# Column sums of the modulation vectors: 32 columns of ones in four column tiles, a diagonal picked on VectorE, and the gate bias in the first sum

## The chip, the cores and the metric

The kernel runs on one core of a Trainium2 chip. The metric is the time of one execution on the device in microseconds (us). The engines are PE (TensorE), DVE (VectorE), ACT (ScalarE), POOL (GpSimd) and SP (SyncE), which issues most of the DMAs. A name with q (SPq, ACTq) is an engine's instruction queue.

## The reference, cut to what matters

Two layers, each with a mixer (layer 0: convolution and latent attention; layer 1: retention) and a mixture of 32 experts. Each of the four sublayers starts from three vectors of 1024 values that depend on `c` alone:

```python
def adaln(c, w, b):
    m = jax.nn.silu(c) @ w + b              # (1, 1024) @ (1024, 3072)
    shift, scale, gate = jnp.split(m, 3, axis=-1)
    return shift, scale, gate

shift, scale, gate = adaln(c, ada_mix_w[l], ada_mix_b[l])
h = x * (1.0 + scale) + shift
y = mixer(h)                                # or hier_moe(h)
x = layer_norm(ALPHA * x + (1.0 + gate) * y, g, b)
```

All of it is float32, with 256 tokens. The weights of the experts, 2 x 32 x 3 MB, are read once in each execution.

## The kernel before, in words

The product `silu(c) @ w` is cut into twelve thirds: m = 3s for the shift of sublayer s, 3s + 1 for its scale, 3s + 2 for its gate. Each third has eight blocks of weights, 128 rows x 1024 columns (n = 8m + k), that SP loads into a ring of four places (two for m of 8 and more). A block is multiplied by the 128 values of `c_silu` of its rows and added to an accumulator of 128 x 1024, two of which take turns (`ada_acc`). That is `ada_sum`: L1345 for the first block of a third, L1348 for the others, in order, on DVE. Seven of the blocks between n = 26 and 47 (the list `SHARED`) are scaled by ACT (L799) and added by POOL (L1901). What is left to do for a third is to sum the accumulator over its 128 partitions.

`third(m, bank)` on PE (L887 to L900) does this sum. For a shift or a scale it makes eight matmuls of one column: the weights are every eighth column of the accumulator, the moving operand is one column of ones, and the result is already laid out as 128 partitions x 8 (value 8p + k stands in partition p, column k). For a gate the ones are the weights, the accumulator moves, 512 columns at a time, and all partitions get the same sum; a second matmul with one row of ones adds the bias, which lies in row 0 of `gates`. On DVE, `third(m, bank)` then adds the bias and, for the scale of s > 0, folds in gain and bias of the previous layer norm (L1364 to L1366); for a gate it adds 1 (L1370). A float32 matmul stands in the trace as two records.

Each engine works through its own program in order, and what it waits for are counters. Around the twelve calls that order is:

- Start: DVE sums thirds 0 and 1 while their blocks arrive, then waits for all small loads (`small_ld`), which ACT issued; PE sums both thirds; DVE (L1378) and ACT (L660) make `hT`, the modulated and transposed input; PE projects it (L1059).
- Attention heads 0 to 7: PE runs scores (L1121, L1122), transposes (L1141), heads (L1145 to L1147) and in between the convolution's matmuls (L1067); DVE does softmax shifts, the convolution and the `ada_sum` calls of three blocks for each head, in its program order. PE calls `third(2)` after head 2, `third(3)` after head 5.
- Out projection: PE turns the heads' output (L1159), calls `third(4)`, multiplies (L1170, 32 records for each half of the tokens) and calls `third(5)` between the halves. The fourth k-step onward needs DVE's copy of the turned output (L1714). DVE calls `third(5)`, sums blocks 56 to 59, does `residual(0, 0)`, sums 60 to 63, does `residual(0, 1)` and the two `normal` (L1411).
- Then PE calls `third(6)` and `third(7)`, turns x (L910) and does the router (L926). DVE calls them behind its `h_banks(1)` and ahead of its part of the router (L1426).
- Experts: in each layer 48 chunks of 2 MB stream into seven places; a chunk is loaded when the one in its place has been used (L981, L1008). PE gathers tokens with L947.
- Retention: 12 column blocks c in two parts each, every part as three products of high and low halves (L1233 to L1235) that ACT (L813) and DVE (L1310) split; POOL does the rotations (L1318 to L1324), which PE turns (L1195). PE calls `third(8)` at c = 4 and `third(9)` at c = 7. After the output projection come `third(10)`, `third(11)`, the turn of x and the router of layer 1.

Of the kernel before, what the change touches and what calls it, by code (L numbers as in the profile page):

```python
# [19 lines left out]
ALU = mybir.AluOpType  # L20
# [8 lines left out]
P = 128  # L29
# [57 lines left out]
C_INVR = C_INVM + ROPE // 2  # L87
C_N = C_INVR + DK // 2

# [8 lines left out]
def shape_constants():  # L98
# [9 lines left out]
    t[:, C_SLOT:C_SLOT + SLOTS] = np.arange(SLOTS)  # L108
    t[:, C_EXP:C_EXP + EXPERTS] = np.arange(EXPERTS)
    for at, dim in ((C_INVM, ROPE), (C_INVR, DK)):  # L110
        inv = np.float32(10000.0) ** (-np.arange(0, dim, 2, dtype=np.float32) / np.float32(dim))
        t[:, at:at + dim // 2] = inv
# [42 lines left out]
def build(nc, a, out):  # L155
    ctx = ExitStack()
    with ctx:
        def sb(name, shape, dt=F32):
            return ctx.enter_context(nc.sbuf_tensor(name, shape, dt))
# [38 lines left out]
        trig_r = sb("trig_r", [P, 2, TT, DK // 2])  # L198
        shift_add = sb("shift_add", [P, KD])
        stats = sb("stats", [P, TT, 2, 6])  # L200
        mv = sb("mv", [P, TT, 2])
# [25 lines left out]
        small_ld = sem("small_ld")  # L227
        pos_rows = sem("pos_rows")
        columns_ps = sem("columns_ps")
        columns_sb = sem("columns_sb")  # L230
# [414 lines left out]
        def _(act):  # L645
# [83 lines left out]
            for s in range(SUBLAYERS):  # L729
                act.dma_start(bias_c[:, s, :, :],  # L730
                             ada_b[s][0:2 * D].rearrange("(u p k) -> p u k", u=2, k=KD)).then_inc(small_ld, 16)

                act.dma_start(gates[0:1, s, :], ada_b[s][2 * D:3 * D].unsqueeze(0)).then_inc(small_ld, 16)
                for u, src in enumerate((lng_d[s], lnb_d[s])):
                    act.dma_start(ln_c[:, s, u, :], src.rearrange("(p k) -> p k", k=KD)).then_inc(small_ld, 16)


# [148 lines left out]
        def _(pe):  # L886
            def third(m, bank):  # L887

                acc, s = ada_acc(m), m // 3
                pe.wait_ge(ada_used, KD * (m + 1))  # L890
                if m % 3 < 2:
                    part = acc.rearrange("q (p k) -> q k p", k=KD)
                    for k in range(KD):
                        ins = pe.matmul(PS[:, bank, k:k + 1], part[:, k, :], ones[:, 0:1], start=True, stop=True)  # L894
                else:
                    for h in range(2):
                        cut = slice(HALF * h, HALF * (h + 1))
                        pe.matmul(PS[:, bank + h, :], ones, acc[:, cut], start=True, stop=False)
                        ins = pe.matmul(PS[:, bank + h, :], ones[0:1, :], gates[0:1, s, cut], start=False, stop=True)
                ins.then_inc(third_ps, 1)  # L900
# [428 lines left out]
        def _(dve):  # L1329
            ch = Chain(dve, dve_chain)  # L1330

            def ada_sum(n):
# [7 lines left out]
                if k == 0:  # L1340
                    if n - 1 in SHARED:
                        dve.wait_ge(ada_used, n)
                    if m >= 2:
                        dve.wait_ge(third_ps, m - 1)
                    dve.tensor_scalar(acc, ada_buf(n), c_silu[:, 0:1], None, ALU.mult).then_inc(ada_used, 1)  # L1345
                else:
# [3 lines left out]
            def third(m, bank):  # L1350


                s, u = m // 3, m % 3
                dve.wait_ge(third_ps, m + 1)
                if u == 0:
                    dve.tensor_tensor(mod_c[:, s, 0, :], PS[:, bank, 0:KD], bias_c[:, s, 0, :], ALU.add).then_inc(third_ready, 1)
                elif u == 1:
                    shift, scale = mod_c[:, s, 0, :], mod_c[:, s, 1, :]
                    ins = dve.scalar_tensor_tensor(scale, PS[:, bank, 0:KD], 1.0, bias_c[:, s, 1, :], ALU.add, ALU.add)
                    if s:  # L1360
# [492 lines left out]
        def _(pool):  # L1853
# [41 lines left out]


            for i, n in enumerate(SHARED):
                acc = ada_acc(n // KD)
# [35 lines left out]
```

## Time and profile before

| what | value |
|---|---|
| time, median of 3 runs | 983.26 us (981.71 to 983.58) |
| time of the profiled execution | 984.04 us |
| span of its instructions | 982.3 us |
| PE busy | 743.9 us (76%) |
| DVE busy | 450.2 us (46%) |
| ACT busy | 233.8 us (24%) |
| POOL busy | 139.0 us (14%) |
| mean granted clock of PE | 0.879 |
| DMA, mean over the span | 313 GB/s |

The span is the time from the first to the last instruction. The granted clock is 1.00 at 2.4 GHz and 0.50 at 1.2 GHz; a value between them is a mean over time at both. Times in a timeline are counted from the start of the span. The busy shares are averages over stages with different limits.

### The profile page before, as it was taken

The page shows a single profiled execution, that of the slowest core. Times are in us where ns is not written, and L with a number is a line of the kernel's source. Part 1 is how long each engine was busy: PE and PEld are TensorE (multiplying, and loading weights), DVE is VectorE, ACT ScalarE, POOL GpSimd, SP SyncE. Part 2 cuts the span into 40 slices and gives each one's busy share as a digit, 9 for nine tenths or more (in the row PEclk, how much of TensorE's full clock was granted, in tenths as well). Part 3 has the DMA queues.
Part 4 walks back from the last instruction along what each step waited for, and adds up shares of the span by engine and source line. Part 5 has one row for each costly group of instructions (what it writes and reads, how often), then busy time and mean ns, then how long its engine had stood idle before and what let it go on. Part 6 is the DMA issues. An engine that isn't in the chain of part 4 may idle for free.

```text
span 982.3 us, 12274 instructions
## 1 busy us (share of the span) xinstructions
PE 743.9 (76%) x5176; PEld 477.9 (49%) x5176; DVE 450.2 (46%) x732; ACT 233.8 (24%) x415; POOL 139.0 (14%) x69
## 2 busy tenths in 40 slices
PE   3599999938777667763897999989928776677763
PEld 2377684625333323321776788868616333233320
DVE  5748666880222012117586875885681220122116
ACT  0024240223111101103323334554033111011101
POOL 0000130060000000017477500000060000000003
PEclk9999799869989888987897999999768887789877
DMA  9979476977999999996484686756525999999992
GB/s 336 363 284 328 152 261 245 381 284 292 408 409 409 409 409 409 409 406 215 160 315 171 232 315 221 282 224 265 223 119 229 409 409 408 410 408 409 409 408 99
DMA packets 93794, 307.74 MB, mean 313 GB/s; under 512 B 10629, under 2 KB 11686, under 8 KB 93610
## 3 DMA queue, kind: packets, MB, share of 16 engines
q1 hardware_dynamic: 91424, 306.84, 81.4%
q8 instruction: 42, 0.69, 0.3%
q10 hardware_dynamic: 2314, 0.10, 0.1%
q14 instruction: 14, 0.11, 0.0%
HBM read 305.87 MB, written 1.05 MB: 312 GB/s over the span
## 4 chain that ended last, share of the span: by engine, by line
PE 44%; DMA 38%; DVE 9%; ACT 3%; POOL 2%; SPq 2%; issue 2%; DVEq 0%; ACTq 0%; POOLq 0%
DMA W<-in_moe_w_up 23%; DMA M<-in_moe_w_up 5%; DMA W<-in_moe_w_gate 5%; PE PS L981 5%; PE PS L1233 4%; PE PS L1234 4%; PE PS L1235 4%; PE PS L1067 4%; PE PS L1170 3%; PE PS L894 3%; DMA W<-in_moe_w_down 2%; DMA M<-in_ada_mix_w 2%; PE PS L947 2%; SPq L494 2%; PE PS L1289 2%
## 5 line engine op out<-in xcount | busy, mean ns | idle before, releaser
L981 PE MATMUL PS<-W,M 128*32 128x256 f32 x1792 | 141.1, 473 | 106.9 <-DMA W<-in_moe_w_gate 53.3
L1536 DVE TENSOR_TENSOR M<-M,PS 128x256 f32<-128x256 f32 x16 | 9.7, 607 | 327.9 <-ACT M L696 327.9
L981 PEld LDWEIGHTS PS<-W,M 128*32 128x32 f32 x1792 | 66.6, 133 | 183.7 <-issue 65.9
L1233 PE MATMUL PS<-w_hi,h_hi 128*128 128x512 f32 x192 | 79.0, 411 | 6.6 <-DVE h_lo L1743 3.7
L1310 DVE TENSOR_TENSOR w_lo<-W,w_hi 128x2048 fp32r<-128x2048 f32 x25 | 63.1, 2524 | 41.8 <-ACT w_hi L813 41.8
L1234 PE MATMUL PS<-w_lo,h_hi 128*128 128x512 f32 x192 | 77.8, 405 | 0.0
L1235 PE MATMUL PS<-w_hi,h_lo 128*128 128x512 f32 x192 | 77.3, 403 | 0.0
L813 ACT ACTIVATE w_hi<-W 128x2048 fp32r<-128x2048 f32 x27 | 51.6, 1915 | 94.5 <-PE PS L1235 94.0
L1881 POOL TENSOR_TENSOR M<-M,gates 128x512 f32<-128x512 f32 x8 | 10.6, 1328 | 441.9 <-DVE M L1515 441.9
L1348 DVE SCALAR_TENSOR_TENSOR M<-M,c_silu 128x1024 f32<-128x1024 f32 x49 | 62.9, 1283 | 14.9 <-DMA M<-in_ada_mix_w 10.7
L696 ACT ACTIVATE M<-PS 128x256 f32<-128x256 f32 x16 | 6.1, 384 | 266.9 <-PE PS L981 266.9
L959 PE MATMUL PS<-M 128*128 128x512 f32 x128 | 62.1, 605 | 2.7 <-DVE M L1525 2.3
L947 PE MATMUL PS<-M 128*128 128x128 bf16 x768 | 51.3, 233 | 12.2 <-DVE M L1504 12.2
L947 PEld LDWEIGHTS PS<-M 128*128 128x128 bf16 x768 | 48.5, 105 | 20.0 <-DVE M L1504 12.5
L689 ACT ACTIVATE M<-PS,mod_c 128x128 f32<-128x128 f32 x128 | 46.6, 467 | 41.7 <-PE PS L947 41.7
L1008 PE MATMUL PS<-W,M 128*32 128x512 f32 x448 | 51.7, 596 | 2.7 <-DVE M L1539 1.8
L1864 POOL TENSOR_TENSOR x<-x,ln_g 128x1024 f32<-128x1024 f32 x6 | 15.1, 2510 | 227.2 <-DVE M L1429 167.4
L1067 PE MATMUL PS<-hT,W 128*128 128x256 f32 x192 | 47.0, 395 | 0.0
L1233 PEld LDWEIGHTS PS<-w_hi,h_hi 128*128 128x128 f32 x192 | 37.8, 197 | 16.4 <-issue 4.6
L1348 DVE SCALAR_TENSOR_TENSOR hT<-W,c_silu,hT 128x1024 f32<-128x1024 f32 x28 | 43.5, 1554 | 2.0 <-DMA W<-in_ada_ffn_w 0.8
L1235 PEld LDWEIGHTS PS<-w_hi,h_lo 128*128 128x128 f32 x192 | 37.9, 197 | 8.4
L1234 PEld LDWEIGHTS PS<-w_lo,h_hi 128*128 128x128 f32 x192 | 37.9, 198 | 7.8
(270 smaller groups left out, 1112.5 us busy)
## 6 DMA issues: line engine op xcount, KB each, us to landing
W<-in_moe_w_gate SPq DMA_DIRECT2D x28, 2048.0 KB, 23.9
W<-in_moe_w_up SPq DMA_DIRECT2D x28, 2048.0 KB, 23.8
W<-in_moe_w_down SPq DMA_DIRECT2D x28, 2048.0 KB, 23.8
W<-in_ret_w_in SPq DMA_DIRECT2D x24, 1024.0 KB, 6.3
M<-in_ada_mix_w SPq DMA_DIRECT2D x40, 512.0 KB, 5.1
M<-in_ada_ffn_w SPq DMA_DIRECT2D x24, 512.0 KB, 4.9
W<-in_ada_ffn_w SPq DMA_DIRECT2D x24, 512.0 KB, 4.3
M<-in_moe_w_gate SPq DMA_DIRECT2D x4, 2048.0 KB, 24.2
```

The source lines that it names most:

```text
L689: ins = act.activation(xselT[:, k, :], PS[:, GATH[g], P * (k % 4):P * (k % 4) + P], ACT.Identity, bias=mod_c[:, 2 * l + 1, 0, k:k + 1], sc ...
L813: act.activation(w_hi[n % 2][:, :], raw, ACT.Copy).then_inc(w_hi_ready, 1)
L947: ins = pe.matmul(o, x_parts[j][:, t, k, :], sel[b][:, t].rearrange("p e s -> p (e s)"), start=(t + j == 0), stop=(t + j == TT + 1))
L959: pe.matmul(PS[:, SCAT[t], :], turn[b][:, 2 * P + P * t:2 * P + P * (t + 1)], y_sb[:, HALF * h:HALF * (h + 1)], start=True, stop=True).the ...
L981: ins = pe.matmul(PS[SLOTS * e:SLOTS * (e + 1), GU, FE * u:FE * (u + 1)], xselT[:, k, SLOTS * e:SLOTS * (e + 1)], w[:, e, FE * kk:FE * (kk ...
L1008: ins = pe.matmul(PS[SLOTS * e:SLOTS * (e + 1), DOWN[h], :], turn[b][:, P * k + SLOTS * e:P * k + SLOTS * (e + 1)], w[:, e, HALF * h:HALF ...
L1067: ins = pe.matmul(PS[:, bank, 256 * half:256 * half + 256], w_conv[j][:, k, P * c:P * (c + 1)], hT[:, k, :], start=(k == 0), stop=(k == KD ...
L1233: pe.matmul(PS[:, n % 4, :], h_hi[:, tok], hi[:, k, :], start=(kk == 0), stop=False)
L1234: pe.matmul(PS[:, n % 4, :], h_hi[:, tok], lo[:, k, :], start=False, stop=False)
L1235: ins = pe.matmul(PS[:, n % 4, :], h_lo[:, tok], hi[:, k, :], start=False, stop=(kk == KD - 1))
L1310: eng.tensor_tensor(w_lo[n % 2][:, :], part_raw(n)[0], w_hi[n % 2][:, :].bitcast(F32), ALU.subtract)\
L1348: dve.scalar_tensor_tensor(acc, ada_buf(n), c_silu[:, k:k + 1], acc, ALU.mult, ALU.add).then_inc(ada_used, 1)
```

## The change

For a shift or a scale, PE now makes four matmuls of 256 columns. The weights are 32 columns of ones, the moving operand is a quarter of the accumulator, and each goes to its own 32 partitions of one bank. All 32 rows of a quarter are then the same sums, of which partition 32j + r needs columns 8r to 8r + 7 of quarter j. DVE multiplies the bank by a repeated 32 x 32 identity (a new part of the table of constants), reduces the 32 products to one and adds the bias. For a gate, the block k = 0 is now summed together with `gates[:, s]`, all of whose rows but row 0 are set to zero by POOL, so the two matmuls with one row are gone. ACT issues the four loads of the gate biases behind all its other small loads, after that memset.

```diff
-C_N = C_INVR + DK // 2
+C_DIAG = C_INVR + DK // 2
+C_N = C_DIAG + 32
...
+    t[:, C_DIAG:C_DIAG + 32] = np.tile(np.eye(32), (P // 32, 1))
...
-                act.dma_start(gates[0:1, s, :], ada_b[s][2 * D:3 * D].unsqueeze(0)).then_inc(small_ld, 16)
                 for u, src in enumerate((lng_d[s], lnb_d[s])):
                     act.dma_start(ln_c[:, s, u, :], src.rearrange("(p k) -> p k", k=KD)).then_inc(small_ld, 16)
+            act.wait_ge(zeroed, 1)
+            for s in range(SUBLAYERS):
+                act.dma_start(gates[0:1, s, :], ada_b[s][2 * D:3 * D].unsqueeze(0)).then_inc(small_ld, 16)
...
                 if m % 3 < 2:
-                    part = acc.rearrange("q (p k) -> q k p", k=KD)
-                    for k in range(KD):
-                        ins = pe.matmul(PS[:, bank, k:k + 1], part[:, k, :], ones[:, 0:1], start=True, stop=True)
+                    for j in range(4):
+                        ins = pe.matmul(PS[32 * j:32 * (j + 1), bank, 0:256], ones[:, 0:32], acc[:, 256 * j:256 * (j + 1)],
+                                        start=True, stop=True)
                 else:
                     for h in range(2):
                         cut = slice(HALF * h, HALF * (h + 1))
-                        pe.matmul(PS[:, bank + h, :], ones, acc[:, cut], start=True, stop=False)
-                        ins = pe.matmul(PS[:, bank + h, :], ones[0:1, :], gates[0:1, s, cut], start=False, stop=True)
+                        ins = pe.matmul(PS[:, bank + h, :], ones, acc[:, cut], start=True, stop=True)
...
-                    dve.tensor_scalar(acc, ada_buf(n), c_silu[:, 0:1], None, ALU.mult).then_inc(ada_used, 1)
+                    if m % 3 == 2:
+                        ins = dve.scalar_tensor_tensor(acc, ada_buf(n), c_silu[:, 0:1], gates[:, m // 3, :], ALU.mult, ALU.add)
+                    else:
+                        ins = dve.tensor_scalar(acc, ada_buf(n), c_silu[:, 0:1], None, ALU.mult)
+                    ins.then_inc(ada_used, 1)
...
+                if u < 2:
+                    made = 2 * (2 * s + u)
+                    picked = W[:, 12032:12288] if m < 4 else M[:, 0:256] if m in (6, 7) else ada_acc(m)[:, 0:256]
+                    dve.tensor_tensor(picked.rearrange("p (r k) -> p r k", k=KD),
+                                      PS[:, bank, 0:256].rearrange("p (r k) -> p r k", k=KD),
+                                      cst[:, C_DIAG:C_DIAG + 32].unsqueeze(2).broadcast_to((P, 32, KD)), ALU.mult)\
+                       .then_inc(column_made, 1)
+                    dve.wait_ge(column_made, made + 1)
+                    dve.tensor_reduce(column[:, :], picked.rearrange("p (r k) -> p k r", k=KD), AX.X, ALU.add)\
+                       .then_inc(column_made, 1)
+                    dve.wait_ge(column_made, made + 2)
...
+            pool.memset(gates[:, :, :], 0.0).then_inc(zeroed, 1)
```

## Rows read from the trace of the kernel before

**Rows 1.** Chain of waits of the span, in order of time: start, us, what.
```profile
33.45 3.98 PE PS L894 x16
...
39.74 14.33 PE PS L1059 x32
...
181.31 7.37 PE PS L894 x32
...
253.06 23.62 DMA W<-in_moe_w_up
```
**Rows 2.** Prices, from the same chain: chunks of the experts, and the gather.
```profile
246.04 1.93 PE PS L981 x32
247.97 2.79 PE PS L947 x48
...
400.96 3.48 PE PS L981 x32
```
**Rows 3.** Prices, from the timeline: two DVE operations on 128x256, and from the page DVE's block sum.
```profile
116.28 0.42 DVE L1672 TENSOR_TENSOR M<-M,PS 128x256 f32<-128x256 f32 x1 [3.50 <-PE PS L1067]
...
121.41 0.41 DVE L1693 TENSOR_REDUCE M<-W 128x1 f32<-128x256 f32 x1
...
L1348 DVE SCALAR_TENSOR_TENSOR M<-M,c_silu 128x1024 f32<-128x1024 f32 x49 | 62.9, 1283 | 14.9 <-DMA M<-in_ada_mix_w 10.7
```
**Rows 4.** Timeline of the start.
```profile
15.22 0.47 ACTq L735 DMA_DIRECT2D ln_c<-in_ln_ffn_b  x1
...
37.45 0.17 DVE L1359 SCALAR_TENSOR_TENSOR mod_c<-PS,bias_c 128x8 f32<-128x8 f32 x1 [3.86 <-PE PS L894]
...
39.74 8.74 PE L1059 MATMUL PS<-W,hT 128*128 128x416 f32 x16 [2.03 <-DVE hT L1378]
```
**Rows 5.** Chain of waits, heads.
```profile
101.51 1.81 PE PS L898 x2
103.33 2.00 PE PS L899 x2
...
114.51 1.73 PE PS L1067 x8
...
127.44 3.75 PE PS L894 x16
```
**Rows 6.** Busy time by stretch; behind POOL: granted clock, DMA share, GB/s.
```profile
101.00:114.00 13.00, 13.00 (x23) 6.10 (x23) 7.95 (x13) 0.52 (x2) 1.09 (x1) 0.50 0.55 181
131.00:135.00 4.00, 4.00 (x13) 3.38 (x14) 2.23 (x7) 1.15 (x1) 0.75 (x1) 0.58 0.98 360
584.00:588.00 4.00, 4.00 (x16) 3.25 (x15) 3.84 (x8) 0.00 (x0) 0.00 (x0) 0.62 0.71 252
```
**Rows 7.** Timeline: POOL's sum of block 41, DVE from the out projection on.
```profile
134.25 2.35 POOL L1901 TENSOR_TENSOR M<-M 128x1024 f32<-128x1024 f32 x1 [5.55 <-ACT M L799]
...
145.59 1.41 DVE L1714 COPY M<-PS 128x256 f32<-128x256 f32 x4
...
167.42 1.29 DVE L1370 TENSOR_SCALAR gates<-PS 128x512 f32<-128x512 f32 x2 [7.05 <-PE PS L899]
...
187.66 0.80 DVE L1411 TENSOR_SCALAR x<-x,mv,rstd 128x1024 f32<-128x1024 f32 x1
...
195.28 3.94 DVE L1426 TENSOR_TENSOR M<-x,M 128x1024 f32<-128x1024 f32 x2 [1.25 <-ACT M L675]
```
**Rows 8.** Timeline of POOL, and chain of waits, in retention.
```profile
552.48 1.29 POOL L1324 TENSOR_TENSOR M<-W 128x512 f32<-128x512 f32 x1
...
556.54 1.75 PE PS L1195 x16
580.10 3.58 PE PS L894 x16
```
**Rows 9.** Timeline behind the output projection of retention.
```profile
703.47 0.81 DVE L1411 TENSOR_SCALAR x<-x,mv,rstd 128x1024 f32<-128x1024 f32 x1 [0.27 <-ACT rstd L669]
...
710.83 1.93 ACT L660 ACTIVATE hT<-PS,mod_c 128x256 f32<-128x256 f32 x4 [7.39 <-PE PS L910]
```

More of the change, by code:

```diff
@@ L199, in build @@
         shift_add = sb("shift_add", [P, KD])
+        column = sb("column", [P, KD])
         stats = sb("stats", [P, TT, 2, 6])
@@ L228, in build @@
         pos_rows = sem("pos_rows")
+        zeroed = sem("zeroed")
+        column_made = sem("column_made")
         columns_ps = sem("columns_ps")
@@ L887, in third @@
             def third(m, bank):
-                acc, s = ada_acc(m), m // 3
+                acc = ada_acc(m)
                 pe.wait_ge(ada_used, KD * (m + 1))
                 if m % 3 < 2:
-                    part = acc.rearrange("q (p k) -> q k p", k=KD)
-                    for k in range(KD):
-                        ins = pe.matmul(PS[:, bank, k:k + 1], part[:, k, :], ones[:, 0:1], start=True, stop=True)
+                    for j in range(4):
+                        ins = pe.matmul(PS[32 * j:32 * (j + 1), bank, 0:256], ones[:, 0:32], acc[:, 256 * j:256 * (j + 1)],
+                                        start=True, stop=True)
                 else:
@@ L1354, in third @@
                 dve.wait_ge(third_ps, m + 1)
+                if u < 2:
[9 more added lines that the diff above has]
+                    dve.wait_ge(column_made, made + 2)
                 if u == 0:
-                    dve.tensor_tensor(mod_c[:, s, 0, :], PS[:, bank, 0:KD], bias_c[:, s, 0, :], ALU.add).then_inc(third_ready, 1)
+                    dve.tensor_tensor(mod_c[:, s, 0, :], column[:, :], bias_c[:, s, 0, :], ALU.add).then_inc(third_ready, 1)
                 elif u == 1:
                     shift, scale = mod_c[:, s, 0, :], mod_c[:, s, 1, :]
-                    ins = dve.scalar_tensor_tensor(scale, PS[:, bank, 0:KD], 1.0, bias_c[:, s, 1, :], ALU.add, ALU.add)
+                    ins = dve.scalar_tensor_tensor(scale, column[:, :], 1.0, bias_c[:, s, 1, :], ALU.add, ALU.add)
                     if s:
```

## The prediction

> **What bounds the kernel now.** I read the chain of waits first. Look there for which of the lines of `third` stand in it, and what follows each. L894 stands in it with seven of its eight thirds: m = 1 at 33.45, m = 3 at 127.44 and m = 4 like it, m = 6 and 7 together at 181.31, m = 9 at 580.10 and m = 10 like it [rows 1, 5, 8]. One such third costs 3.6 to 4.0 us for eight columns, at either clock. The gate's pairs L898 and L899 stand in it four times, once for each gate [rows 5]. Between a router and the end of its experts DMA waits of some 24 us fill the chain, each behind 2 us of matmuls [rows 1, 2]: there the stream of chunks decides, and as it starts when the router is done, everything saved ahead of it moves it whole. The table of stretches is next, for the granted clock: it is at half behind L894, and during L898 and L899 when PE came out of a pause [rows 6]. Last comes DVE's timeline around each site, for what is late next.
>
> **Prices.** The new sum is a step of four 128x32 tiles of 256 columns. L981 does four such steps in 32 records: 1.93 us at full clock, 3.48 at half [rows 2], so one costs 0.48 or 0.87 us, in place of 3.6 to 4.0. On DVE, a product out of PSUM takes 0.42 us and a reduction of 256 elements 0.41 [rows 3]; with 0.03 us between dependent operations each shift or scale pays 0.9 us more. The broadcast operand and the stride of eight elements have no row of their own. I bound each operation below by 0.17 us, the 128x8 operation [rows 4], and above by 1.28, which a block sum of 1024 columns takes [rows 3], and take the rows of the same size. L899 goes entirely.
>
> What speaks against column tiles: the chain goes from 32-column tiles (L981) straight to full tiles (L947), 246.04 + 1.93 = 247.97, without a gap [rows 2]. By the Trainium skill, "TensorEngine Tiling (Array Packing)", section Key Properties, changing the tiling mode drains the engine. The row shows no drain over and above what L981's own records hold; by the page alone I would estimate some tenths of a microsecond for the sixteen changes that the eight sums bring, by the row nothing.
>
> **Site by site** (m is the third; a site's gain is how much earlier the chain runs behind it).
>
> m = 0, 1. PE gets third 1 at 33.45; the add that ends it starts at 37.45 and ends at 37.62 [rows 1, 4]. PE comes from a pause, so 0.87 us and a short end. DVE does third 0 meanwhile, 0.17 + 0.9, until 34.6, then third 1 until 35.65. Gain 1.95. Then the projection: its first 16 records take 8.74 us, all 32 take 14.33, so the last 16 take 5.6 [rows 1, 4]; 3.1 us are lost, which is about 6 us at half speed from the start of the dense run. That moves along, so I count neither gain nor loss.
>
> m = 2. PE at 101.5: L898 and L899, 1.81 + 3 x 2.00 = 7.8 us, with the clock at 0.50 until 114 [rows 5, 6]. The two L899 are 4.0 us. Besides, the clock may come back sooner, since what then runs is dense, as at 39.74. The work from 101.51 to 114.51 + 1.73 = 116.24 is about 6.2 us at full speed: 1.73 for L898, twice 1.73 for L1067, 1.0 for the scores and transposes between. With 6 us at half speed first it ends at 110.7, a gain of 5.5; if the clock stays at half until 114 as before, this work ends at 113.9, a gain of 2.3. I take 5.0, near the first.
>
> m = 3, 4, 5. PE alone would give: m = 3, 3.75 - 0.48 = 3.3, and the half clock behind it [rows 5, 6], 4 x 0.42 = 1.7; m = 4 the like, 3.2 and 1.5; m = 5 two L899 at full clock, 2.1. Sum 11.8. But DVE and POOL have their own chain of block sums. POOL ends block 41 at 136.6, having waited for ACT's scaling and its load, which do not come sooner by m = 3. Then two sums at 1.3 [rows 3], POOL 2.35, two sums, 1.41 of copies, some 9.1 in all, so DVE's copy of the turned heads is done at 145.7, against 145.59 + 1.41 = 147.0 before [rows 7]: 1.3 sooner. The next eight sums follow behind that, and before they ended 7.05 us ahead of the gate's add at 167.42. So DVE can take that add 1.3 + 7.05 = 8.3 us sooner and no more. I take 8.3. The 0.9 of m = 3 and m = 4 are inside it.
>
> m = 6, 7. Here 7.37 us of PE go, yet the gain is 0.2: PE ends them at 181.31 + 7.37 = 188.68, and the turn of x needs DVE's `normal`, which ends at 187.66 + 0.80 = 188.46 [rows 1, 7]. DVE, busy without a pause since the gate's add, is what is late next. It does thirds 6 and 7 behind `h_banks`, where they now cost 1.8 us more, and the wait for ACT that follows covers 1.25 [rows 7]: a loss of 0.5. Together -0.3.
>
> m = 8. PE gives two L899 at full clock, 2.1, and 1.7 of a half clock behind them (a stretch like those of [rows 6]). What is late next is POOL's rotation, which ends at 552.48 + 1.29 = 553.8; PE turns its result at 556.54 [rows 8]. So at most 2.8; I take 2.7.
>
> m = 9. 3.58 - 0.48 = 3.1, and the stretch of 0.62 behind it, 4 x 0.38 = 1.5, with half a microsecond ahead of that stretch [rows 6, 8]. ACT and DVE split the parts that follow while PE is at the part ahead of them, and I see no wait of PE for them there. Gain 5.1.
>
> m = 10, 11. PE would give 3.1 + 4.0 and more. Late next is the second `normal`, 703.47 + 0.81 = 704.3. Behind it DVE does third 10, four operations like [rows 4]'s, 0.8 us before and 1.7 now, so scale and shift are ready at 706.0, and ACT starts `hT` there instead of at 710.83 [rows 9]. Gain 4.8; the sums of DVE's third 11 and `h_banks` fit in.
>
> Covered: the first block of a gate goes from about 0.8 us (L1411 is of its kind [rows 7]) to 1.28 [rows 3], four times, beside loads or PE's matmuls; uncovered it would be 0.5 each. POOL's memset has 4096 columns; at POOL's 2.35 us for 1024 [rows 7] it ends near 10 us. ACT's last small load is issued at 15.22 [rows 4], so the wait holds nothing up, and no one asks for them before third 1 at 33.4. The larger table adds 16 KB.
>
> The sum: 1.95 + 5.0 + 8.3 - 0.3 + 2.7 + 5.1 + 4.8 = 27.6 us. The span goes from 982.3 to 954.7; with the 1.7 us around it (984.04 - 982.3) 956.4, and as the profiled execution lies 0.8 above the median of the runs, 955.7.
>
> The granted clock falls to 0.50 behind L894 and behind L899 though PE is busy all the while (3.38 us of weight loads in the 4 us at 0.58) [rows 6]. In the Trainium skill, "TensorE: Matmul & The Clock Gate", Part 1, the half clock is the default state and the engine's activity releases it. The rows agree as far as they show it at full speed only ahead of such stretches and some time behind them. By the rule too much pausing brings the half clock back, which speaks for the first rival below, as the new kernel has pauses where L894 was; by the rows alone the clock stays up at m = 3, 4, 8 and 9, where full-size matmuls stand on both sides.
>
> **The rivals.**
> 1. The clock does not change its ways: it stays at half at m = 2, and falls around the new short sums as well, since PE now pauses or changes tiles. For it: its phases have a pause in them anyhow. Against: the half clock follows L894 and L899, not L1067. Then m = 2 gives 2.3 to 4, m = 9 3.1, m = 8 2.1, m = 3 to 5 stay near 8: with the rest as above 22.7 us, 960.6.
> 2. The block sums set more: loads of 0.5 MB that come late hold DVE and POOL through the heads (POOL waited 5.55 us at block 41 [rows 7]). Then m = 2 is worth 2.5 and m = 3 to 5 are worth 5, a sum of 21.8: 961.5. Against: the loads are asked for when sums are done, so they come sooner too.
> 3. They set less: loads arrive early and PE gets its 11.8, and m = 2 gives 5.5: 31.6 us, 951.7.
> 4. The four tiles run one after another, not beside each other: 1.9 us a third in place of 0.48. At m = 1 and 9 that is 1.4 us each or more, at m = 3 and 4 partly inside what DVE takes anyhow, in all 3 to 6 us: 959 to 962. L981's rows speak against it.
> 5. Slower than before: the bias loads of the gates, now behind POOL's memset, end later than 33.4, and `small_ld` holds PE and DVE. Each microsecond beyond costs one. To eat 27.6 us it would have to end at 61, a memset of 15 ns a column, six times POOL's 2.3 ns. Then 984 and more.
>
> **How the numbers follow.** Forecast (with 951.5 to 959.5 as its own range) 0.64; rival 1 0.13, rival 2 0.12, rival 3 0.05, rival 4 0.02, rival 5 0.02, and 0.02 for savings that are hidden altogether. Range 951.5 to 963.5: below it only a part of rival 3, above it rival 5 and mixtures of 1 and 2. Faster by over 0.2% (2 us, what a measurement of this kernel can tell from no change) 0.96, within it 0.02, slower 0.02.
>
> **What would show it.** L894 as 64 records of 128x32 tiles, 0.5 to 1 us for each eight; no L899. `mod_c` of third 1 at about 35.7. The clock at 1.00 behind m = 3, 4, 8 and 9, and sooner back than 12 us at m = 2. The gate's add of m = 5 some 15 us sooner, behind DVE and not PE; PE idle for 3 to 5 us ahead of the turns of x. The first chunk wait 15 us sooner, the router of layer 1 some 28. The prediction is wrong if the clock falls all the same, if the pause of PE at 136 to 146 is much longer or missing, or if DVE's product and reduction take over 0.6 us each.

## The result and the profile after

The changed kernel takes 959.3 us (957.83 to 960.79, 4 runs) against 982.88 (981.71 to 983.58, 4 runs): a ratio of 0.976, 95% interval 0.974 to 0.979. It is 23.6 us faster. Forecast were 955.7, with a range of 951.5 to 963.5, so direction and range hold. The profiled execution took 960.79, its span 958.9 against 982.3: 23.4 us where the sum of the prediction said 27.6. Three of its seven terms were far off, m = 2 by 4.1 us too small and m = 3 to 5 and m = 8 by 4.4 and 3.5 too large, so they partly cancel.

The line numbers of after: L899 is the new sum in column tiles, L904 the sum of a gate, L1367 the product with the diagonal, L1372 the reduction, L1390 a gate's add, L1357 a block sum, L1064 the projection, L1072 the convolution, L1315 `w_lo`, L1323 to L1329 POOL's rotation, L1200 the turn of its result. First the chain of waits of after (start, us, what), where L894 stood seven times and the gate's pairs four times before [rows 1, 5]:

```profile
38.02 13.20 PE PS L1064 x32
...
115.51 7.43 DMA M<-in_ada_ffn_w
143.31 5.90 DMA M<-in_ada_mix_w
150.54 5.13 DMA M<-in_ada_mix_w
180.73 3.84 DVE M L1446 x2
...
237.30 23.71 DMA W<-in_moe_w_up
...
536.04 3.28 POOL M L1329
539.36 3.15 PE PS L1200 x16
```

No sum over partitions is among its long pieces any more. Where they stood are now loads of modulation weights (115 to 155), DVE, and POOL's last operation with the turn that waits for it. The experts wait for their chunks as before, 23.7 us at a time [rows 1].

The two new DVE operations and the new sum, from their lines in after (ns min/median/max, first and last start, form) and one sum in PE's timeline:

```profile
L899 PE MATMUL PS<-M,cst x48: 379/517/636, 20.3 to 169.0; 128*32 128x256 f32 x48
L1372 DVE TENSOR_REDUCE column<-M x3: 609/610/616, 137.7 to 179.3; 128x8 f32<-128x256 f32 x3
...
118.40 0.64 PE L899 MATMUL PS<-M,cst 128*32 128x256 f32 x8
118.97 0.49 PE L1126 MATMUL PS<-W 96*128 96x128 f32 x2
```

A third is eight records now; from the first of them to the next instruction pass 0.57 us, where 0.48 were forecast and 3.6 to 4.0 stood before. The four tiles run beside each other, so rival 4 is out. The Trainium skill, "TensorEngine Tiling (Array Packing)", Key Properties, says that a change of tiling mode drains the engine. If the 0.09 us over the forecast are that drain, it costs a tenth of a microsecond a sum; no run here separates it. The product takes 0.42 us, as forecast, the reduction 0.61, not 0.41.

A table of the profiled executions shows where the time went. A site's gain is how much earlier the chain runs behind it, as in the prediction; the marks are start times.

| Up to | before | after | gain here | forecast |
|---|---|---|---|---|
| m = 0, 1: first matmul of the projection | 39.74 | 38.02 | 1.7 | 1.95 |
| projection and heads 0 to 2: matmuls of head 2's output | 100.09 | 97.40 | 1.0 | 0 |
| m = 2: the same of head 3 | 116.07 | 104.33 | 9.1 | 5.0 |
| m = 3, 4, 5: the gate's add | 167.42 | 151.82 | 3.9 | 8.3 |
| m = 6, 7: DVE's first operation of the router | 195.28 | 180.64 | -1.0 | -0.3 |
| router and experts of layer 0: POOL's rotation | 497.09 | 480.52 | 1.9 | 0 |
| m = 8: end of the turn of the heads | 558.29 | 542.51 | -0.8 | 2.7 |
| m = 9: ACT's last split in the retention's parts | 642.08 | 622.24 | 4.1 | 5.1 |
| output projection: second `normal` | 703.47 | 685.72 | -2.1 | 0 |
| m = 10, 11: DVE's first operation of the router | 714.72 | 692.33 | 4.6 | 4.8 |
| experts of layer 1: last operation | 977.92 | 954.54 | 1.0 | 0 |

The forecast sites come to 21.6 us in place of 27.6, and the others add 1.8.

### The profile page after: what moved, and what is told of

Read it like the earlier page. It is cut to its first block, busy times and chain, and to the rows that moved or that the text cites. A ratio compares the mean times of both kernels' runs of the same rounds, so it can differ in the third digit from the quotient of the medians.

```text
span 958.9 us, 12131 instructions
## 1 busy us (share of the span) xinstructions
PE 699.5 (73%) x5096; PEld 438.8 (46%) x5096; DVE 464.7 (48%) x748; ACT 233.8 (24%) x415; POOL 144.1 (15%) x70
## 4 chain that ended last, share of the span: by engine, by line
DMA 43%; PE 26%; DVE 17%; POOL 6%; issue 3%; ACT 3%; SPq 1%; DVEq 0%; ACTq 0%; POOLq 0%
DMA W<-in_moe_w_up 18%; DMA W<-in_moe_w_gate 10%; DMA M<-in_moe_w_up 5%; DMA W<-in_moe_w_down 5%; DMA M<-in_ada_mix_w 4%; PE PS L986 4%; DVE M L1357 3%; PE PS L1238 3%; PE PS L1239 3%; PE PS L1240 3%; PE PS L952 2%; PE PS L1294 1%; PE PS L1296 1%; PE PS L1295 1%; DVE M L1548 1%
## 5 line engine op out<-in xcount | busy, mean ns | idle before, releaser
L1238 PE MATMUL PS<-w_hi,h_hi 128*128 128x512 f32 x192 | 76.6, 399 | 7.2 <-DVE h_lo L1763 3.7
L1315 DVE TENSOR_TENSOR w_lo<-W,w_hi 128x2048 fp32r<-128x2048 f32 x25 | 63.7, 2549 | 35.2 <-ACT w_hi L819 35.2
L1239 PE MATMUL PS<-w_lo,h_hi 128*128 128x512 f32 x192 | 75.7, 394 | 0.0
L1357 DVE SCALAR_TENSOR_TENSOR M<-M,c_silu 128x1024 f32<-128x1024 f32 x49 | 62.9, 1283 | 16.0 <-DMA M<-in_ada_mix_w 12.1
L952 PE MATMUL PS<-M 128*128 128x128 bf16 x768 | 49.2, 228 | 12.2 <-DVE M L1524 12.2
L694 ACT ACTIVATE M<-PS,mod_c 128x128 f32<-128x128 f32 x128 | 46.6, 469 | 39.7 <-PE PS L952 39.7
L952 PEld LDWEIGHTS PS<-M 128*128 128x128 bf16 x768 | 46.4, 103 | 19.2 <-DVE M L1524 12.5
L1884 POOL TENSOR_TENSOR x<-x,ln_g 128x1024 f32<-128x1024 f32 x6 | 15.1, 2513 | 216.5 <-DVE M L1449 159.4
L1072 PE MATMUL PS<-hT,W 128*128 128x256 f32 x192 | 45.9, 388 | 0.0
L1357 DVE SCALAR_TENSOR_TENSOR hT<-W,c_silu,hT 128x1024 f32<-128x1024 f32 x28 | 44.6, 1593 | 1.3 <-DMA W<-in_ada_mix_w 0.5
L709 ACT ACTIVATE M<-PS 128x512 f32<-128x512 f32 x32 | 19.1, 597 | 91.2 <-PE PS L1013 91.2
```

The lines of the kernel that those rows point to most:

```text
L694: ins = act.activation(xselT[:, k, :], PS[:, GATH[g], P * (k % 4):P * (k % 4) + P], ACT.Identity, bias=mod_c[:, 2 * l + 1, 0, k:k + 1], sc ...
L952: ins = pe.matmul(o, x_parts[j][:, t, k, :], sel[b][:, t].rearrange("p e s -> p (e s)"), start=(t + j == 0), stop=(t + j == TT + 1))
L1072: ins = pe.matmul(PS[:, bank, 256 * half:256 * half + 256], w_conv[j][:, k, P * c:P * (c + 1)], hT[:, k, :], start=(k == 0), stop=(k == KD ...
L1238: pe.matmul(PS[:, n % 4, :], h_hi[:, tok], hi[:, k, :], start=(kk == 0), stop=False)
L1239: pe.matmul(PS[:, n % 4, :], h_hi[:, tok], lo[:, k, :], start=False, stop=False)
L1315: eng.tensor_tensor(w_lo[n % 2][:, :], part_raw(n)[0], w_hi[n % 2][:, :].bitcast(F32), ALU.subtract)\
```

## The experiments

All times below are medians; the ratio is to runs of the kernel before beside them, whose medians there were 977 to 981 us (983 beside after). So kernels are compared by their ratios, after's is 0.976, and differences of 1 or 2 us between medians say nothing. The profiled execution is one of the runs and can lie at either end of them.

**The two parts alone.** `e1_bias_only` keeps only the bias in the first block sum:

```diff
-                    for j in range(4):
-                        ins = pe.matmul(PS[32 * j:32 * (j + 1), bank, 0:256], ones[:, 0:32], acc[:, 256 * j:256 * (j + 1)],
-                                        start=True, stop=True)
+                    part = acc.rearrange("q (p k) -> q k p", k=KD)
+                    for k in range(KD):
+                        ins = pe.matmul(PS[:, bank, k:k + 1], part[:, k, :], ones[:, 0:1], start=True, stop=True)
```

> Of the change only the second part: the gate bias goes into the first block sum, the K=1 matmuls are gone; shift and scale are summed by the one-column matmuls of before. My theory now: the K=1 matmuls cost 4.0 us at m=2 and 4.0 at m=11 (four at 1.0 at half clock, two pairs), 2.1 at m=5, where the gate's add waited 7 us for PE, and nothing at m=8, where POOL's rotation beside a busy DVE takes back what PE saves; with 1 us of clock at m=2 about 11 us, 972. The prediction's terms would give 2.1 more at m=8: 970. Rival: the gain of m=2 (9.2 us in the full change) is all in this part, as the clock doesn't fall: then the end of head 3's convolution comes 9 us sooner here too, and the time is 967 to 968.

`e2_tiles_only` keeps only the column tiles:

```diff
-                        ins = pe.matmul(PS[:, bank + h, :], ones, acc[:, cut], start=True, stop=True)
+                        pe.matmul(PS[:, bank + h, :], ones, acc[:, cut], start=True, stop=False)
+                        ins = pe.matmul(PS[:, bank + h, :], ones[0:1, :], gates[0:1, m // 3, cut], start=False, stop=True)
```

> Of the change only the first part: shift and scale by 32 columns of ones in four tiles and the diagonal; the gate bias stays with its K=1 matmuls, and the small loads as before. My theory: 2.8 us up to the projection (m=0, 1), nothing at m=2, 6 to 8 at m=3 to 5, -1 at m=6 and 7, nothing at m=8, 3 to 4 at m=9, 3.1 at m=10: 14 to 17 us, 966 to 969. With e1's 11 that is 25 to 28 against the 23.4 of both, as at m=10 and 11 the two parts hide behind the same wait for DVE (7.1 singly, 4.7 together). Rival: the clock's gain at m=2 belongs to this part (fewer half-clock stretches before it): then the four gate matmuls at m=2 run at full clock here too, and it is 5 us more, 961 to 964.

Measured: 970.8 us (ratio 0.991, 0.986 to 0.996) and 965.0 (0.986, 0.982 to 0.990). By medians the two gain 10.6 and 16.5 us, 27.1 in all, against 23.6 together; by the ratios they gain 0.9 and 1.4%, 2.3% in all, against 2.4%. So the times alone don't show an overlap. The profiled executions do: they gain 15.1 and 19.1 us of span, 34.2 in all, against 23.4. Their marks say where. m = 2 gives 9.1 us in after, 7.4 in e1 (99.61 to 108.22, 8.6 us long, where before it was 16.0) and 0.2 in e2 (97.55 to 113.38). So what m = 2 gives belongs to the bias, which was e1's rival (its time of 967 to 968 did not come, though); e2's rival falls. m = 3 to 5 give 6.7 us in e2 and 0.6 in e1, but only 3.9 in after. Behind the second `normal`, either part alone gives what after has, 6.0 in e1 and 5.2 in e2 against 5.6: there each part hides the other. PE's timeline at m = 2 (start, us, engine, line, form, count, idle before). In e2:

```profile
97.55 0.69 PE L1149 MATMUL PS<-W,M 128*128 128x64 f32 x2 [2.32 <-ACT M L792]
...
98.88 2.02 PE L902 MATMUL PS<-M,cst 128*128 128x512 f32 x2
100.83 2.07 PE L903 MATMUL PS<-gates,cst 1*128 1x512 f32 x2
102.83 2.08 PE L902 MATMUL PS<-M,cst 128*128 128x512 f32 x2
104.84 2.07 PE L903 MATMUL PS<-gates,cst 1*128 1x512 f32 x2
106.84 0.80 PE L1125 MATMUL PS<-W 96*128 96x128 f32 x2
```

In e1:

```profile
100.33 2.82 PE L904 MATMUL PS<-M,cst 128*128 128x512 f32 x4
102.95 0.63 PE L1126 MATMUL PS<-W 96*128 96x128 f32 x2
103.38 1.06 PE L1127 MATMUL PS<-W 96*128 96x256 f32 x2
104.23 2.10 PE L1072 MATMUL PS<-hT,W 128*128 128x256 f32 x8
```

In after:

```profile
97.40 0.43 PE L1150 MATMUL PS<-W,M 128*128 128x64 f32 x2 [2.03 <-ACT M L794]
...
98.12 1.94 PE L904 MATMUL PS<-M,cst 128*128 128x512 f32 x4
...
100.55 1.89 PE L1072 MATMUL PS<-hT,W 128*128 128x256 f32 x8
```

In e2 the four pairs take 2.0 us each and the clock stays at half; in e1 it is at half for a few records only; in after the four records take 1.94 us, 0.44 each, all at full. The stretches by granted clock say the same (columns: PE, PEld, DVE, ACT and POOL busy with counts, granted clock, DMA share, GB/s). Before:

```profile
104.00:110.00 6.00, 6.00 (x9) 1.74 (x8) 2.31 (x3) 0.00 (x0) 0.00 (x0) 0.50 0.68 229
```

After:

```profile
98.00:104.00 6.00, 6.00 (x29) 4.57 (x29) 5.79 (x9) 1.88 (x7) 1.39 (x1) 1.00 0.56 183
```

And e2:

```profile
104.00:110.00 6.00, 6.00 (x13) 3.12 (x12) 2.95 (x6) 0.00 (x0) 0.00 (x0) 0.50 0.61 190
```

That the clock holds at m = 2 isn't certain in the new kernel. With the same sums there it held in the profiled executions of after and of seven further kernels below, and fell in those of `e7_fill` and `b5`: PE idle for 2.47 and 2.63 us, then half clock until about 105, and the site 10.1 and 10.0 us long in place of 6.9 (98.83 to 108.82 in b5, whose four records of the sum are below). That is a gain of 6, near the 5.0 forecast.

```profile
100.16 3.73 PE L904 MATMUL PS<-M,cst 128*128 128x512 f32 x4
```

The length of the pause ahead doesn't decide it alone: in after itself PE was idle for 2.03 us ahead of m = 2 and the clock held, and for 2.09 us at 125.77, and it was at 0.50 from 127 to 130.

**Late loads or DVE's sums at m = 3 to 5?** The next pair loads the blocks 24 to 63 at half their columns, before and after the change:

```diff
-                sp.dma_start(ada_buf(n), rows8(ada_w[s])[:, k, D * u:D * (u + 1)]).then_inc(ld, 16)
+                w = D // 2 if 3 * KD <= n < LATE else D
+                sp.dma_start(ada_buf(n)[:, 0:w], rows8(ada_w[s])[:, k, D * u:D * u + w]).then_inc(ld, 16)
```

> The kernel before, with the blocks 24 to 63 of the modulation weights loaded at half their columns (the other half of each sum takes what lay in the buffer): the loads of the heads and of the first output projection are half as large. Only a look at the trace, as the partner of the next kernel. PE is what sets this stretch here, so its gate's add of m=5 should stay near 167 (166 to 167.5).

> The kernel after, with the same halved loads. In the kernel after, DVE waited for loads at 120 to 123 (1.7 us) and at 143 to 150 (2.4 us), and ACT's scaling waited for one 3.2 us at 124. If late loads cap m=3 to 5 (the prediction's rival 2), the gate's add of m=5 comes 3 to 5 us sooner than 151.82, at 147 to 149, and the pair differs by 18 to 20 us there instead of 15.6. If DVE's own work caps it (it was busy 5.7 of every 6 us from 98 to 118 at two or three block sums of 1.3 a head), it is 1 to 2 us sooner, 150 to 151.

Measured, one execution each: h_before 975.6 us, h_after 958.8. In h_after the gate's add starts at 147.60, 4.2 us sooner than in after: the loads do hold it. Of these 4.2, 1.8 are there at head 3 already (102.56 against 104.33), 2.4 come at m = 3 to 5. DVE's timeline in after:

```profile
143.61 1.28 DVE L1357 SCALAR_TENSOR_TENSOR M<-M,c_silu 128x1024 f32<-128x1024 f32 x1 [0.33 <-DMA M<-in_ada_mix_w]
145.63 1.29 DVE L1357 SCALAR_TENSOR_TENSOR M<-M,c_silu 128x1024 f32<-128x1024 f32 x1 [0.74 <-DMA M<-in_ada_mix_w]
147.67 1.29 DVE L1357 SCALAR_TENSOR_TENSOR M<-M,c_silu 128x1024 f32<-128x1024 f32 x1 [0.75 <-DMA M<-in_ada_mix_w]
149.23 2.67 DVE L1357 SCALAR_TENSOR_TENSOR M<-M,c_silu 128x1024 f32<-128x1024 f32 x2 [0.27 <-DMA M<-in_ada_mix_w]
151.82 1.28 DVE L1390 TENSOR_SCALAR gates<-PS 128x512 f32<-128x512 f32 x2
```

In h_after:

```profile
137.83 9.61 DVE L1358 SCALAR_TENSOR_TENSOR M<-M,c_silu 128x1024 f32<-128x1024 f32 x7
147.60 1.29 DVE L1391 TENSOR_SCALAR gates<-PS 128x512 f32<-128x512 f32 x2 [0.16 <-PE PS L905]
```

In after a block arrives about every 2 us and takes DVE 1.28; with half the bytes seven run without a pause, and the add then waits for PE, 0.16 us. The expectation for h_before failed: its add came at 158.97, not near 167. PE had no pause ahead of m = 2 there, so the old gate sums ran at full clock, 1.0 us a pair, and the clock fell behind them only for some 3 us (site 11.0 us long, 96.88 to 107.89). So the loads also set the pause of 2.62 us ahead of m = 2 in the kernel before, and the price of the K=1 matmuls, 2.0 or 1.0 us a pair, hung on it.

The pair also shows what m = 2 is worth where neither kernel has a pause ahead of it, by one execution each. h_before, from the clock's stretches:

```profile
98.00:102.00 4.00, 4.00 (x11) 1.22 (x10) 3.83 (x10) 1.39 (x6) 2.18 (x1) 1.00 0.48 145
102.00:106.00 4.00, 4.00 (x14) 3.15 (x13) 3.90 (x6) 0.00 (x0) 0.00 (x0) 0.57 0.36 100
```

h_after:

```profile
98.00:102.00 4.00, 4.00 (x22) 3.43 (x21) 3.89 (x7) 1.88 (x7) 1.03 (x1) 1.00 0.36 115
102.00:106.00 4.00, 3.78 (x22) 3.09 (x20) 3.86 (x7) 0.00 (x0) 0.00 (x0) 1.00 0.57 167
```

Behind the old sums the clock fell though PE was busy all the while; behind the new ones it didn't. The site takes 11.0 us in h_before and 6.8 in h_after: 4.2 us, of which the two pairs at full clock are 2.1.

`e5_scale_later` asks whether the order on ACT holds the heads 4 to 7:

```diff
                 act.activation(probT[:, b, :], PS[:, 2 + b, 0:3 * P], ACT.Copy).then_inc(probT_ready, 1)
+                scale_block(h - 1)
                 if h + 1 < HEADS:
                     probabilities(h + 1)
```

> The kernel after, but ACT scales the shared block of a head (L805) only behind the next head's copy of the transposed probabilities (L794), so that its wait for a load no longer stands in front of what PE waits for. If that order is what held the heads 4 to 7, PE's waits of 2.1, 0.9 and 0.3 us for L794 go, and the transposes of the heads' output (133.4) come 2 to 3 us sooner. If DVE's block sums hold them, POOL gets its block later, DVE's next sum behind POOL waits, and 133.4 stays or moves out by 1 us.

Measured: 957.6 us (ratio 0.977, 0.974 to 0.979), with the transposes of the output at 133.91 against 133.40. PE's waits for L794 went and others took their place, for the probabilities, which wait for DVE's softmax shift behind its block sums. ACT's timeline in after:

```profile
124.19 1.15 ACT L805 ACTIVATE M<-M,c_silu 128x1024 f32<-128x1024 f32 x1 [3.16 <-DMA M<-in_ada_ffn_w]
```

PE's and ACT's in e5:

```profile
128.89 0.55 PE L1150 MATMUL PS<-cst,W 128*128 128x128 f32 x3 [2.97 <-ACT W L787]
...
127.85 0.40 ACT L785 ACTIVATE W<-W,M 128x128 f32<-128x128 f32 x1 [2.48 <-DVE M L1718]
```

So m = 3 to 5 are held by the chain of block sums: loads, ACT, POOL and DVE in turn, as the prediction's cap said. The one change of order that was run, ACT's, doesn't free them.

**m = 8.** Three kernels bear on it. `e3_turn_later` moves the second turn behind another chunk, on PE and with its copies on DVE:

```diff
-                if c == 5:
+                if c == 6:
                     turn_heads(1)
```

> The kernel after, with one thing moved: TensorE turns the second half of the rotated heads one chunk later (c = 6, not 5), and DVE copies them there. My theory: m=8's gain was lost because PE reached this turn sooner than POOL's last rotation ends, and POOL's last operation took 3.3 instead of 1.3 us beside a DVE that has no pause any more; with the turn behind another chunk's matmuls, PE doesn't wait: 3 to 4 us faster than after, 955 to 956.5. Rival: DVE's own work (w_lo and block sums, without a pause from 508 to 546) sets this stretch; then PE waits for w_lo instead and it is 959, as after.

Measured: 960.6 us (ratio 0.981, 0.977 to 0.986), as after. PE no longer waits for POOL, but now for DVE's `w_lo`. The theory that POOL alone is late falls. `e6_turn_fewer` also takes two block sums out of chunk 4:

```diff
-LATE_AT = (3, 3, 2, 3, 3, 3, 3, 3, 3, 3, 2, 1)
+LATE_AT = (3, 3, 2, 3, 1, 3, 3, 3, 3, 3, 3, 2)
```

> As e3 (the second turn of the rotated heads one chunk later), and two of the late block sums taken out of chunk 4, where they ran 4.6 us ahead of DVE's w_lo beside POOL's rotation; one more is put into chunk 11 and the others move along. In e3 PE waited for that w_lo instead of for POOL (2.4 us) and nothing was gained. If the shared time of DVE and POOL is what took m=8's gain, the w_lo comes 4 us sooner, PE does not wait there, and the scores of chunk 7 (565.26 in the kernel after) come 2.5 to 4 us sooner: 955.5 to 957. If the parts' loads or ACT's halves are next, they stay within 1 us: 959.

Measured: 957.9 us (ratio 0.978, 0.976 to 0.980), 0.9 above the upper end of what was expected. Of the stretch it gives what was asked: from the last two `normal` of layer 0's experts to the second `normal` behind retention the profiled executions take 241.6 us before, 239.6 in after, 240.1 in e3 and 233.4 in e6. Not all of the 6.2 us is the edit's: e5, whose retention is after's, takes 236.7. DVE's timeline in the kernel before, beside POOL's last operation [rows 8]:

```profile
553.15 2.77 DVE L1310 TENSOR_TENSOR w_lo<-W,w_hi 128x2048 fp32r<-128x2048 f32 x1 [1.80 <-ACT w_hi L813]
```

DVE and POOL in after:

```profile
530.30 4.62 DVE L1357 SCALAR_TENSOR_TENSOR hT<-W,c_silu,hT 128x1024 f32<-128x1024 f32 x2
534.84 3.35 DVE L1315 TENSOR_TENSOR w_lo<-W,w_hi 128x2048 fp32r<-128x2048 f32 x1
...
536.00 3.31 POOL L1329 TENSOR_TENSOR M<-W 128x512 f32<-128x512 f32 x1
```

PE and DVE in e3:

```profile
539.70 0.50 PE L1238 MATMUL PS<-w_hi,h_hi 128*128 128x512 f32 x1 [2.41 <-DVE w_lo L1315]
...
531.73 4.62 DVE L1357 SCALAR_TENSOR_TENSOR hT<-W,c_silu,hT 128x1024 f32<-128x1024 f32 x2
536.27 3.37 DVE L1315 TENSOR_TENSOR w_lo<-W,w_hi 128x2048 fp32r<-128x2048 f32 x1
```

DVE in e6:

```profile
530.52 2.29 DVE L1315 TENSOR_TENSOR w_lo<-W,w_hi 128x2048 fp32r<-128x2048 f32 x1 [1.11 <-ACT w_hi L819]
```

Read the durations: `w_lo` takes 2.29 us alone and 3.35 beside POOL, a block sum 1.28 or 2.31, POOL's operation 1.29 [rows 8] or 3.31. Each waits for the other by turns. Before, DVE waited 1.80 us for ACT, until 553.15, while POOL began its last operation at 552.48, so that half of it ran alone; in after ACT's half is there 21.7 us sooner, at 531.46, while POOL's last operation begins only 16.5 sooner, and DVE has no pause that leaves POOL alone. The Trainium skill, "SBUF — State Buffer", section "Who interferes with whom", says that a DVE instruction with two inputs in SBUF contends with a GpSimd instruction that reads SBUF. The rows agree: `w_lo` and the block sum read two tiles each, and both are drawn out.

But the whole time of e6 is only 1.4 us under after's by medians, and not under it by the ratio. Its profiled span is 4.8 us shorter (954.1), but that execution is the fastest of e6's four (956.01), and after's is the slowest of its four (960.79). Besides, its experts of layer 1 take 235.8 us from their first matmul to their last operation, against 234.0 to 234.4 in before, after, e1, e2, e3, e4 and e5; b3 takes 237.4 and `e7_fill` 237.1. What draws them out stays open. It doesn't go with the order in the retention: b4, with e6's, takes 234.4, and h_after, with after's, 235.7.

**The reduction.** `e4_contiguous` writes the product with the 32 rows of a k side by side:

```diff
-                                      PS[:, bank, 0:256].rearrange("p (r k) -> p r k", k=KD),
-                                      cst[:, C_DIAG:C_DIAG + 32].unsqueeze(2).broadcast_to((P, 32, KD)), ALU.mult)\
+                                      PS[:, bank, 0:256].rearrange("p (r k) -> p k r", k=KD),
+                                      cst[:, C_DIAG:C_DIAG + 32].unsqueeze(1).broadcast_to((P, KD, 32)), ALU.mult)\
```

> The kernel after, but the diagonal product is written with the 32 rows of a k side by side, so that the reduction reads in order and the product reads PSUM at a stride of eight elements. If the stride is what makes the reduction 0.61 us and not 0.41, it takes 0.41 here, and the product 0.42 to 0.6 (PSUM at a stride). If it is the eight outputs, it stays at 0.61. Five such pairs lie on the path (m=0, 1, 6, 7, 10): at most 1 us faster, 958.3; else 959.3.

Measured: 958.7 us (ratio 0.979, 0.975 to 0.983). Its lines for the reduction and the product:

```profile
L1372 DVE TENSOR_REDUCE column<-M x3: 420/421/421, 137.2 to 177.7; 128x8 f32<-128x256 f32 x3
...
L1367 DVE TENSOR_TENSOR M<-PS,cst x3: 414/415/418, 136.8 to 177.2; 128x256 f32<-128x256 f32 x3
```

The stride in SBUF costs 0.19 us; the same stride in PSUM costs the product nothing (0.415 in both kernels). The whole time can't tell 1 us, and the rows can.

**The clock in the pauses.** In after, the output projection starts at half clock (records of 0.63 us from 630.96 until 635.6), in before at full, behind pauses of the same lengths, 3.0 us and then 1.3 or 1.7. `e7_fill` puts matmuls that nobody reads in front of three such places:

```diff
+            def keep_up(n, bank):
+                for _ in range(n):
+                    pe.matmul(PS[:, bank, :], ones, cst[:, 0:HALF], start=True, stop=True)
...
+            keep_up(6, 7)
             for n in range(3):
                 turn_y(n)
```

> The kernel after, with matmuls whose result nobody reads put into three of TensorE's pauses: 6 of 128x512 ahead of the first turn of the retention's output (PE idle from 625 to 627.8), 4 ahead of the first router's turn of x (idle 169.6 to 173.4), 7 ahead of the second's (idle 681.7 to 685). If it is the pause that lets the clock fall, the output projection behind 631 runs at full clock from its first record (0.23 between records, not 0.43) and its end comes 2 us sooner, and the router's matmuls (5.6 and 4.9 us in the kernel after) take 3.6: 3 to 5 us in all, of which at most the 2 of the projection and 1 each at the routers reach the end: 956. If the clock falls for a reason of its own, nothing changes or the filling delays what follows: 959 to 961.

Measured: 965.4 us (ratio 0.984, 0.979 to 0.990), 6 us slower than after and outside both expectations. I had sized it wrong: a matmul of 512 fp32 columns is two records, the twelve took 7.08 us, and they stood behind PE's wait for ACT (3.06 us idle ahead of them), so they came after the pause. The projection then did run at full clock throughout, 45.8 us from its first record to its last against 47.9. The filling explains only part of the loss: in the profiled execution e7 is 2.2 us behind after at the first rotation, where the clock had fallen at m = 2, 3.8 at the router of layer 1, and the other 3.9 come behind it, most of them in the experts (237.1 against 234.2 us). `b5` puts three such matmuls ahead of that wait; PE's timeline there:

```profile
622.22 2.74 PE L1266 MATMUL PS<-cst 128*128 128x512 f32 x6
625.36 1.53 PE L1277 MATMUL PS<-cst,M 128*128 128x128 f32 x12 [0.40 <-ACT M L836]
628.60 0.47 PE L1296 MATMUL PS<-w_hi,yT_hi 128*128 128x512 f32 x1 [1.72 <-DVE yT_lo L1820]
628.91 0.40 PE L1297 MATMUL PS<-w_lo,yT_hi 128*128 128x512 f32 x1
```

The filling lies in the pause and no record behind it is at half clock. But b3, without any filling, had none either, nor had before and h_before; in e2 the turns were at half clock and the projection at full. What is shown is that the clock was full in the projection behind all three fillings (e7, b4, b5), and at half at its start in seven of the eleven profiled executions without. That the filling is the cause isn't shown by so few. In "TensorE: Matmul & The Clock Gate", Part 1, of the Trainium skill the half clock is the default that activity lifts. The trace agrees where the clock fell behind a pause; in h_before it fell to 0.50 at 102 with PE busy all the while.

**Putting it together.** `b3` is e6 with e4's product, and with

```diff
+                if j == OUT_PARTS - 3:
+                    third(10, 4)
...
+            third(6, 6)
             h_banks(1)
-            for m, bank in ((6, 6), (7, 7)):
-                third(m, bank)
+            third(7, 7)
```

and DVE's third 10 ahead of `residual(2, 0)`. `b4` adds e7's fillings to it, `b5` is e6 with e4's product and the one filling that was shown.

> What the runs point to, together: e6's later turn and its fewer block sums in chunk 4 (6 us sooner by the profile at the scores of chunk 7), e4's product in the order of the reduction (0.2 us at each of five places on the path), the sum of third 10 on PE before the last two parts of the output projection and on DVE before the residual instead of after it (2 us), third 6 on DVE ahead of h_banks, in a pause of 1 us. The sum is 9 to 10 us against the kernel after: 950 (948 to 954). If what e6 gained is given back in the second layer's experts, as 2.6 us of it were, it is 953 to 956.

> b3 with the fillings of e7. If the pause lets the clock fall, 2 to 4 us better than b3: 947; else as b3 or 1 us worse.

> e6's later turn and fewer block sums in chunk 4, e4's product in the order of the reduction, and three matmuls of 128x512 without a reader in the pause of TensorE ahead of the retention's output projection (from 624.7 to 627.8 in the kernel after), in front of its wait for the head copies, so that they end within it (6 records of 0.43 us, 2.6 us). Without b3's earlier sum of third 10 and third 6, which gained 0.5 us each at most and lost it again. If the pauses there let the clock fall, the projection runs at full clock throughout and is 2 us shorter than in e6; with e4's 0.8 us the time is 955 to 956. If the clock holds or falls by chance whatever stands in the pause, it is as e6, 957 to 958.

Measured: b3 959.0 us (ratio 0.979, 0.975 to 0.982), b4 960.8 (0.981, 0.976 to 0.986), b5 957.1 (0.977, 0.973 to 0.980). b3 and b4 miss by 9 and 14 us. The earlier third 10 brought ACT's `hT` 0.55 us closer to `normal` (2.15 us behind it, 2.70 in after), while the retention took 2.5 us more than in e6 and the experts 1.6 more. b5 took 46.6 us for the projection, at full clock but only 1.1 under e6's 47.8, where 2 were expected (PE waits 0.57 us for `w_lo` in it), and is not measurably better than after (0.976, 0.974 to 0.979). I found no version that clearly beats the change as it is.

## Why the prediction came out as it did

**Held.** L894 and L899 gone, a third in about half a microsecond, the tiles beside each other. m = 0, 1: 1.7 us for 1.95. m = 9: 4.1 for 5.1. m = 10, 11: 4.6 for 4.8, bounded by the second `normal` and DVE's third behind it, as worked out. The clock was at 1.00 behind m = 3, 4, 8 and 9, so rival 1 did not come there. Layer 1's router came 22.4 us sooner, not 28. The memset was done at 4.2 us (3.5 us long), not near 10, and the gates' loads were issued by 15.8: rival 5 never arose.

**Of its signs of being wrong** one came true and one in half. It named a pause of PE between 136 and 146, ahead of the out projection, that would be "much longer or missing". It is missing: from its turns at 133.40 on, PE has no idle time until behind the gate's sum. Its waits lie in the heads instead, the longest 2.09 us at 125.77. And the reduction takes over 0.6 us (0.61), the product does not (0.42).

**m = 2, the term's size: 5.0 forecast, 9.1 measured.** The step that failed is "with 6 us at half speed first". The stretch came at full clock from its first record. e1 (7.4) and e2 (0.2) show that the term hangs on the missing K=1 matmuls, b5 and e7 that it is about 6 where the clock falls at PE's pause, h_before and h_after that it is 4.2 where neither kernel has a pause. So 3 us of the 9.1 are how the clock fell out in the execution profiled. The pause ahead was 2.62 us before and 2.03 in after, which may be why, but its length doesn't decide it alone. I took the pause as given, and it belonged to the loads.

**m = 3, 4, 5: 8.3 forecast, 3.9 measured.** The cap was right and was put at the right place. It said that DVE can take the gate's add 8.3 us sooner than before and no more, with m = 2 behind it. But a cap is on the time of the add, not on a term: whatever m = 2 gives comes off it. Up to the add the forecast was 1.95 + 5.0 + 8.3 = 15.25 us and 15.60 came. So the two misses are one: PE's gain went to m = 2 and then ran into the same chain of sums, rival 2's mechanism, which in h_after gave back 4.2 us when the loads were halved. b5 and e7 show it best. Their clock fell at m = 2, and they reach head 3's matmuls 4.5 and 4.7 us later than after (108.82 and 109.06 against 104.33), but the add only 0.9 and 1.2 later (152.73 and 153.02 against 151.82): 6.0 and 5.9 us at m = 2, then 7.4 at m = 3 to 5. As a separate term 8.3 was wrong, and e2, where m = 2 gives nothing, got 6.7 there. Within the stretch, the forecast had DVE's copy of the turned heads 1.3 us sooner and what follows it 7.0; from head 3 to the copy 2.1 us were lost (it starts at 135.94, 9.7 sooner than before, where 11.7 were gained up to head 3), and 6.0 gained behind it.

**m = 6, 7: -0.3 forecast, -1.0 measured.** The price of the reduction, 0.61 in place of 0.41 us, is in there twice, 0.4 us; with it at 0.42 (e4) the stretch from the gate's add to the router takes 28.1 us, not 28.8 (27.9 before).

**m = 8: 2.7 forecast, -0.8 measured.** "What is late next is POOL's rotation, which ends at 552.48 + 1.29": that end was read as fixed. Its last operation took 1.29 us because DVE was waiting beside the first half of it, and with PE earlier that wait is gone. The turn behind it then ran at half clock, 3.15 us in place of 1.75 [rows 8]. In e1, e5 and e7 the distance from POOL's first operation to the turn is 56.7 or 56.8 us, the 2.6 us less that the term said; in before it is 59.3 and in after, e2, e4 and h_after 58.8 to 59.0. So the term comes or not by how the two engines' instructions fall against each other.

**Not in the sum.** The clock ahead of the output projection (-2.1), which by the runs can go either way, and small gains behind m = 0, 1 (L1064 13.20 us, 14.33 before [rows 1]) and in both routers. The first is read from the lengths of the records alone, which shrink to half within L1064 in both kernels; the granted clock in the stretches of 39 to 47 reads 1.00 in both.

## What to carry to other kernels

When a cap is named, subtract the gains upstream from it before a term is written. Before a wait's end is used as "late next", look at what ran beside it: an instruction of 1.3 us alone may take 3.3 beside one on DVE that reads the same memory, and a faster engine ahead is what brings them together. Let a reduction read in order and put the stride on the side of PSUM, where it was free. And matmuls put into a pause cost nothing only if they end inside it: place them ahead of the wait and count records, not instructions (that they pay is not shown here).

## What was not expected of the hardware

- A pair of K=1 matmuls of 512 columns costs 2.0 us where the clock is at half and 1.0 where it isn't, and where it was at half it stayed there all through them (0.50 from 104 to 110 in before and e2, some 14 us at half in all). With sums over 128 partitions in their place it was at half for some 3 us in e1 and some 7 in b5 and e7. In h_before it was at full all through them and fell for some 3 us behind them.
- Two instructions, one of DVE and one of POOL, that both read SBUF twice are drawn out by about the other's length: 1.28 to 2.31, 2.29 to 3.35, 1.29 to 3.31 us.
- A reduction over 256 elements to eight sums: 0.61 us at a stride of 32 bytes in SBUF, 0.42 in order.
- With the same instructions, profiled stretches differ by 3 us with the clock at one place (m = 2) and by 2 at another (the output projection), which is as much as after's timed runs scatter (957.8 to 960.8).
